# One mean product per norm, and cross attention's output product in three rounded products

**Profiler page.** One profiled execution on the slowest core, in us unless ns is written; L12 is line 12 of the kernel. 1 busy time (PEld: TensorE's weight loads), 2 busy tenths in 40 slices (PEclk: granted clock), 3 DMA queues, 4 the chain that ended last, 5 costly groups with the idle time before them and its releaser, 6 DMA issues.

```text
span 3812.6 us, 48709 instructions
## 1 busy us (share of the span) xinstructions
PE 3723.8 (98%) x19696; PEld 2915.2 (76%) x19696; DVE 2060.8 (54%) x3220; ACT 1437.8 (38%) x2373; POOL 87.0 (2%) x135
## 2 busy tenths in 40 slices
PE   7999999999999999999999999999999999999999
PEld 6787888888866657887777687688877766877887
DVE  4554464554543346556986444643379664455334
ACT  4333332222345433334344453422234445443222
POOL 0000000000000000001000000000010000000000
PEclk9999999999999999999999999999999999999999
DMA  6322534333210023333222122333332212323331
GB/s 208 115 78 61 160 105 123 95 117 105 73 46 21 26 72 100 93 96 108 96 86 78 56 92 96 89 94 97 89 112 92 78 56 94 105 67 100 100 100 56
DMA packets 395116, 346.16 MB, mean 91 GB/s; under 512 B 11984, under 2 KB 357584, under 8 KB 394768
## 3 DMA queue, kind: packets, MB, share of 16 engines
q1 hardware_dynamic: 387936, 321.71, 27.6%
q0 software_dynamic: 6960, 21.34, 2.0%
HBM read 330.96 MB, written 2.10 MB: 87 GB/s over the span
## 4 chain that ended last, share of the span: by engine, by line
PE 85%; DVE 7%; ACT 4%; issue 2%; DMA 1%; POOL 1%; DVEq 0%; ACTq 0%; POOLq 0%
PE ps L488 54%; PE ps L499 5%; PE ps L501 4%; PE ps L500 4%; DVE WL L426 1%; PE ps L2610 1%; PE ps L2632 1%; PE ps L839 1%; PE ps L2205 1%; PE ps L2192 1%; ACT WH L418 1%; DMA arena_m<-arena_m 1%; PE ps L721 1%; PE ps L3356 1%; PE ps L3357 1%
## 5 line engine op out<-in xcount | busy, mean ns | idle before, releaser
L426 DVE TENSOR_TENSOR WL<-ring,WH 128x2048 fp32r<-128x2048 f32 (+2 forms) x239 | 492.9, 2062 | 313.2 <-ACT WH L418 313.0
L418 ACT CAST WH<-ring 128x2048 fp32r<-128x2048 f32 (+2 forms) x239 | 411.0, 1720 | 425.5 <-PE ps L488 319.7
L488 PE MATMUL ps<-MH,WH 128*128 128x512 f32 x976 | 380.0, 389 | 2.7 <-DVE WL L426 1.4
L488 PE MATMUL ps<-MH,WL 128*128 128x512 f32 x976 | 379.7, 389 | 0.0
L488 PE MATMUL ps<-ML,WH 128*128 128x512 f32 x976 | 379.7, 389 | 0.0
L488 PE MATMUL ps<-IH,WH 128*128 128x512 f32 (+1 forms) x892 | 329.6, 370 | 4.8 <-DVE X L1862 2.9
L488 PE MATMUL ps<-IL,WH 128*128 128x512 f32 (+1 forms) x892 | 326.4, 366 | 0.0
L488 PE MATMUL ps<-IH,WL 128*128 128x512 f32 (+1 forms) x892 | 325.8, 365 | 0.0
L499 PE MATMUL ps<-MH,WH 128*128 128x512 f32 x768 | 320.9, 418 | 2.4 <-DVE WL L426 2.4
L501 PE MATMUL ps<-MH,WL 128*128 128x512 f32 x768 | 301.6, 393 | 0.0
L500 PE MATMUL ps<-ML,WH 128*128 128x512 f32 x768 | 300.4, 391 | 0.0
(11 more groups left out here) (350 smaller groups left out, 6923.6 us busy)
## 6 DMA issues: line engine op xcount, KB each, us to landing
ring<-in_w_in SPq DMA_DIRECT2D x62, 1024.0 KB, 5.1
ring<-in_w_ada SPq DMA_DIRECT2D x48, 1024.0 KB, 7.8
ring<-in_ffn_w_up SPq DMA_DIRECT2D x88, 512.0 KB, 5.0
ring<-in_w_gu SPq DMA_DIRECT2D x88, 512.0 KB, 5.0
ring<-in_ffn_w_down SPq DMA_DIRECT2D x28, 768.0 KB, 4.7
ring<-in_w_down SPq DMA_DIRECT2D x28, 768.0 KB, 4.4
ring<-in_gla_w_in SPq DMA_DIRECT2D x24, 512.0 KB, 3.9
arena_m<-arena_m POOLq DMA_DIRECT2D x72, 128.0 KB, 3.0
```

Of the source, the lines that this page charges most:

```text
L418: nc.scalar.copy(split_slot(key, WH), raw_slot(key)).then_inc(act_done, mark("act", ("rounded", k)))
L426: nc.vector.tensor_tensor(split_slot(key, WL), raw_slot(key), split_slot(key, WH).bitcast(F32), ALU.subtract).then_inc(dve_done, mark("dve ...
L488: m = nc.tensor.matmul(out, l, r, start=(i == 0), stop=(i == len(pairs) - 1))
```

**Timings so far.**

| | before |
|---|---|
| time, median of 3 (lowest, highest) | 3816.22 us (3815.0, 3816.49) |
| profiled execution: its own time, its span | 3814.43 us, 3812.6 us |
| mean granted TensorE clock, share of full | 0.998 |
| PE busy | 3723.8 us (98%) |
| DVE busy | 2060.8 us (54%) |
| ACT busy | 1437.8 us (38%) |
| POOL busy | 87.0 us (2%) |
| chain that ended last | PE 85%, DVE 7%, ACT 4%, issue 2%, DMA 1%, POOL 1% |

**Task.**

```python
def rmsnorm_2(x, g):
    y = x32 * lax.rsqrt(jnp.mean(x32 * x32, axis=-1, keepdims=True) + EPS)
    return y.astype(x.dtype) * g

for l in range(DEPTH):                       # DEPTH = 2
    xn = rmsnorm_2(x, norm_mix[l])           # norm "m", follows a feed-forward down product
    ...                                      # three attentions, gates, up products
    x = x + y @ w_out[l]
    x = x + memory_cross_attention(rmsnorm_2(x, norm_cross[l]), mem_n, w_q_x[l], w_kv_x[l], w_o_x[l])
    x = x + swiglu(rmsnorm_2(x, norm_ffn[l]), w_gu[l], w_down[l])   # norm "f", follows cross attention

def memory_cross_attention(hn, mem_n, w_q, w_kv, w_o):   # 4 heads of 64, 256 keys
    ...
    o = jnp.einsum('bhqm,bmhd->bqhd', p, kv[:, :, 1]).reshape(b, s, H_X * HEAD_DIM)
    return o @ w_o                           # 512x256 by 256x1024
```

**Patch.** In the raw norms the squares of all eight slices go into one sum: GpSimd adds slices 1 to 5, VectorE 6 and 7, and one mean product stands behind the second slice (k = 1) of the raw product. In cross attention ScalarE writes the output rounded (high part), VectorE subtracts it from the PSUM tile (low part), the output weights are split like the others, and the product is made of three rounded products. The output weights thereby take the next place in the order of splits, and the split of the first feed-forward weights moves into the stage of the output product: ScalarE's part before slice 0, VectorE's before slice 1.

```diff
-                piece(("xo", l), [(0, cols(io["w_o_x_2"][l], 0, 1024))])
+                piece(("xo", l), [(0, cols(io["w_o_x_2"][l], 0, 1024))], True)
...
-        RAW_MEANS = 3
+        RAW_MEAN_AT = 1
+        POOL_SUMS = DT - 2
...
+        def by_pool(spec, i):
+
+            return raw(spec) and i < POOL_SUMS
...
-                out.append(bool(0 < n < DT - 2 and i and tiles[i - 1] == (n - 1, t0, tn)))
+                out.append(bool(0 < n < (DT if raw(spec) else DT - 2) and i and tiles[i - 1] == (n - 1, t0, tn)))
...
         def square_sum_dve(spec, i):
 
-            if i < 0 or not summed_squares(spec)[i] or raw(spec):
+            if i < 0 or not summed_squares(spec)[i] or by_pool(spec, i):
                 return
...
+            if by_pool(spec, i - 1):
+                nc.vector.wait_ge(pool_done, at(("hsq_summed", key, i - 1)))
             nc.vector.tensor_tensor(a, a, b, ALU.add).then_inc(dve_done, mark("dve", ("hsq_summed", key, i)))
...
-                if k < RAW_MEANS:
-                    mean_pe(spec, DT - RAW_MEANS + k)
+                if k == RAW_MEAN_AT:
+                    mean_pe(spec, DT - 1)
...
             if raw(spec):
+                square_sum_dve(spec, DT - 1)
                 raw_dve(spec, DT - 1)
...
+            def o_low_dve(i):
+                nc.vector.wait_ge(act_done, at((name, "oh", i)))
+                nc.vector.tensor_tensor(items[i]["low"], ps[:, ob(i), 0:P], items[i]["out"].bitcast(F32), ALU.subtract).then_inc(
+                    dve_done, mark("dve", ("free", (name, "o", i)), (name, "O_low")))
...
                 att["max_dve"](s)
                 if s > 1:
                     att["norm_dve"](s)
+                att["o_low_dve"](s)
+
+        def xo_pe(l):
+            key = ("xo", l)
+            nc.tensor.wait_ge(dve_done, at((("cross", l), "O_low")))
+            w = split_weights(key)
+            for n in range(DT):
+                m = mms3(take((key, "out", n, CTX)), [(two(w, k, 128 * n, 128 * n + 128), (XOH[:, k, :], XOL[:, k, :])) for k in range(2)])
+                m.then_inc(pe_done, mark("pe", (key, "out", n, CTX), split_used(key)))
...
-                residual_pe(("xo", l), lambda k, t0, tn: XO[:, k, :], MAIN, hnorms["f", l], [(("xo", l), 0, 8)])
+                xo_pe(l)
...
-                residual_act(hnorms["f", l])
+                residual_act(hnorms["f", l], (after(("xo", l)),))
...
-                residual_dve(("xo", l), MAIN, None, hnorms["f", l])
+                residual_dve(("xo", l), MAIN, None, hnorms["f", l], (after(("xo", l)),))
```

More of the change, by code:

```diff
@@ L156, in build @@
         stage_b = overlay("stage_b", [P, STAGE], F32, 2 * HALF)
+        stage_br = overlay("stage_br", [P, STAGE], F32R, 2 * HALF)
         inter_words = 2 * GROUP * TOK
@@ L618, in raw, with summed @@
             return spec[0] in RAW
-        def summed(spec):
-            return pool_done if raw(spec) else dve_done
+        def by_pool(spec, i):
+            return raw(spec) and i < POOL_SUMS
+        def summed(spec, i):
+            return pool_done if by_pool(spec, i) else dve_done
         def summed_squares(spec):
@@ L641, in square_act @@
             if i >= 2 and summed_squares(spec)[i - 1]:
-                nc.scalar.wait_ge(summed(spec), at(("hsq_summed", key, i - 1)))
+                nc.scalar.wait_ge(summed(spec, i - 1), at(("hsq_summed", key, i - 1)))
             elif i >= 2:
@@ L663, in square_sums_pool @@
             for i, (n, t0, tn) in enumerate(residual_tiles(spec)):
-                if summed_squares(spec)[i]:
+                if summed_squares(spec)[i] and by_pool(spec, i):
                     a, b = NSQ[:, i % 2, 0:tn], NSQ[:, 1 - i % 2, 0:tn]
@@ L712, in mean_pe @@
             if summed_squares(spec)[i]:
-                nc.tensor.wait_ge(summed(spec), at(("hsq_summed", key, i)))
+                nc.tensor.wait_ge(summed(spec, i), at(("hsq_summed", key, i)))
             else:
@@ L913, in residual_act @@
             for i, (n, t0, tn) in enumerate(residual_tiles(spec)):
-                if early and n in SPLIT_ACT_AT:
+                if n in SPLIT_ACT_AT[:len(early)]:
                     split_act(early[SPLIT_ACT_AT.index(n)])
@@ L931, in residual_dve @@
             for n in range(DT):
-                if early and n in SPLIT_DVE_AT:
+                if n in SPLIT_DVE_AT[:len(early)]:
                     split_dve(early[SPLIT_DVE_AT.index(n)])
@@ L2259, in o_act @@
             def o_act(i):
+                freed = [] if "low" in items[i] else [("free", (name, "o", i))]
                 nc.scalar.wait_ge(pe_done, at((name, "o", i)))
-                nc.scalar.copy(items[i]["out"], ps[:, ob(i), 0:P]).then_inc(act_done, mark("act", ("free", (name, "o", i)), (name, "O")))
+                nc.scalar.copy(items[i]["out"], ps[:, ob(i), 0:P]).then_inc(act_done, mark("act", (name, "oh", i), (name, "O"), *freed))
+            def o_low_dve(i):
+                nc.vector.wait_ge(act_done, at((name, "oh", i)))
+                nc.vector.tensor_tensor(items[i]["low"], ps[:, ob(i), 0:P], items[i]["out"].bitcast(F32), ALU.subtract).then_inc(
+                    dve_done, mark("dve", ("free", (name, "o", i)), (name, "O_low")))
             def at_step(f, lag):
@@ L2270, in pair_attention @@
                     "exp_act": at_step(exp_act, 0), "pt_act": at_step(pt_act, t_lag), "o_act": at_step(o_act, pv_lag),
-                    "max_dve": at_step(smax_dve, 0), "norm_dve": at_step(norm_dve_, t_lag - 1), "steps": N + pv_lag}
+                    "max_dve": at_step(smax_dve, 0), "norm_dve": at_step(norm_dve_, t_lag - 1), "o_low_dve": at_step(o_low_dve, pv_lag), "steps": N + pv_lag}
         def rope_pe(items, perm, banks=(None,)):
@@ L2779, in build @@
         XV = xa(2, CTX)
-        XO = xa(2, SEQ)
+        XOH, XOL = (stage_br[:, at_:at_ + 2 * SEQ].rearrange("p (a b) -> p a b", b=SEQ) for at_ in (xa.at, xa.at + 2 * SEQ))
+        xa(4, SEQ)
         XP = xa(4 * CTX)
@@ L3475, in cross_attention @@
                     its.append(dict(keys=CTX, bias=None, heads=(), q=XQ[:, hp, qs], k=XK[:, hp, :],
-                                    v=lambda k, hp=hp: XV[:, k, 128 * hp:128 * hp + 128], out=XO[:, hp, qs],
+                                    v=lambda k, hp=hp: XV[:, k, 128 * hp:128 * hp + 128], out=XOH[:, hp, qs], low=XOL[:, hp, qs],
                                     qk_made=[("xks", l, hp), ("xqs", l, hp)] if qt == 0 else [], v_made=None))
```

**Estimate beforehand.** TensorE, busy 98% of the span, was taken as the bound, so what counts is when it can go on. Terms: 5.2 (cross attention) + 1.2 (feed-forward norms) + 0 (mixer norms) = about +6 us, so 3822 us; range 3814 to 3829.

**Outcome.** Run time stayed within half a per cent, up by 0.24%.

| | before | after |
|---|---|---|
| median (lowest, highest) of 14 runs each | 3815.37 us (3810.55, 3816.77) | 3824.28 us (3821.34, 3825.09) |
| profiled execution, span | 3812.6 us | 3822.2 us |
| mean granted TensorE clock | 0.998 | 0.997 |
| PE busy | 3723.8 us | 3716.1 us |
| DVE busy | 2060.8 us | 2073.5 us |

The ratio is 1.0024, with a 95% interval of [1.0017, 1.0031]: 8.9 us slower, with TensorE 7.7 us less busy.

What follows compares the result with a forecast made beforehand.

Steps and rivals of the forecast that it cites:

- the steps of cross attention: Cross attention: VectorE waits each step for ScalarE's copy; four steps grow 0.5 us, tail 0.3; 2.6 us per layer, 5.2 in all.
- the mixer norms: Two mixer norms: a wait of about 1.7 us for the mean cancels the saving, net 0.
- GpSimd's sums set the pace: Feed-forward norms: GpSimd's sums pace the squares; another square and two sums of about 0.65 us must follow.
- the idle time: Feed-forward norms: TensorE arrives after 13.7 us, the mean is ready after some 19, so it idles about 5 us.
- the forecast loss of 0.6 us per layer: Output product and feed-forward norm: about 5 us idle, with 1.7 and 3.0 saved, loses 0.6 us per layer.
- The output product: Cross attention: 16 products taking 13.97 us become 48 rounded passes, about 11.0; 3.0 us less, twice, 5.9 us.
- The chances: Whole kernel: faster 0.1, within 0.2% 0.58, slower 0.32.

**Why the prediction was right.**

Forecast was 3822 us, slower by some 6; measured were 3824.28 us, slower by 8.9. The waits, their causes and the stages that grew or shrank were as forecast; one term was left out, and two were a little too large. Stage by stage, the forecast terms add up to 6.4 us; the half clock added 4.1, and the steps of cross attention and the mixer norms came out 0.9 and 0.3 lower: 9.3 us, where the times differ by 8.9.

**The main cause, outright.** In the two norms ahead of the feed-forward blocks TensorE came to the one mean product 4.91 and 4.94 us before the sum of the squares was ready, and behind that wait it ran at half clock (granted 0.51 and 0.50 in the first 3.5 us). From the raw product to the first product of normalised x these norms took 18.49 and 19.56 us in place of 13.96, +10.1 us together. With the mean product moved behind the sixth raw slice, and nothing else altered, they took 13.99 and 13.97 us and the kernel 3816.33 us, which can't be told from the kernel before (3814.43 us in that series, ratio 1.0004 [0.9994, 1.0014]).

**Why the sum is late.** The prediction said that GpSimd's sums set the pace. ScalarE squares a slice only when GpSimd has added the one before, and in the kernel before GpSimd's sums start 2.07 us apart, 2.09 after; five of them, then square, sum, square, sum. The mean was forecast ready some 19 us after the output product starts: it began 18.80 us (2431.81 - 2413.01) after it. TensorE's own work up to there was forecast at 13.7 us: it fell idle after 13.89 (18.80 less the wait of 4.91). So the idle time came out as said. Most of the loss comes with the cross attention part. With that part alone, three mean products as before, TensorE waited 3.08 and 3.03 us, for a sum of only six squares, and the kernel took 3822.02 us, 7.6 above the kernel before (1.0023 [1.0013, 1.0032]). With the mean product changed alone it waited 1.25 us, the two norms took 13.74 and 13.72 us, and the time did not move (1.0001 [0.9992, 1.0011]). Only both together made the wait of 4.9 us. Of the 3.66 us between the waits of 1.25 and 4.91, 2.85 come from TensorE being there earlier (it fell idle 16.74 us after the output product's start with the mean changed alone, 13.89 with both) and 0.81 from the sum being ready later (17.99 against 18.80). In the trace that lies behind the 2.28 us of weight split on VectorE that now stand before slice 1; no run moved the split alone.

**The term left out: the clock.** The prediction counted the idle time and let TensorE go on at full pace. From the mean product to the first product of normalised x the changed kernel takes 10.69 and 11.74 us in its profiled execution; with the mean changed alone, for the same instructions, 9.16 and 9.17. The half clock (granted 0.51 and 0.50) thus cost 1.5 us in layer 0 and 2.6 us in layer 1, 4.1 together: the forecast loss of 0.6 us per layer, output product and raw product taken together, became 2.1 and 3.1. That is all by which these two stages exceed the forecast; with it the sum would have been about 10 us. The size is not fixed: with VectorE's subtraction a step later, and nothing behind the steps altered, the same stretch took 11.62 us in layer 0.

The Trainium skill, "TensorE: Matmul & The Clock Gate", Part 1, says that TensorE's clock has two levels, 1.2 and 2.4 GHz, and goes to the lower after idling. The rows agree on the levels (0.51 and 1.00 of full) and on idling ahead of the fall; that not every wait is followed by one, the last section shows.

**The steps of cross attention.** The prediction put 2.6 us on each layer, because VectorE would wait in every step for ScalarE's copy; its own parts, four steps of 0.5 and a tail of 0.3, add up to 2.3. Measured from the first maximum to the output product: +2.15 and +2.19. Its estimate of 0.25 us for the subtraction was close: 0.29 us. With the subtraction one step later, the maxima came at the old pace (14.30 us from first to last, not 16.12) and the kernel took 3819.64 us, 5.2 above the kernel before in place of 8.9: the wait was the cause, not the subtraction itself.

**The output product.** Forecast 3.0 us less per layer, measured 2.41 and 2.47. The rest appears in the stage behind: the first raw slice took 1.78 us (2422.99 to 2424.77) behind the full-precision products and takes 1.36 us (2424.01 to 2425.37) behind rounded ones. Both together give 2.8 to 2.9 us: the term was right, 0.4 us of it come up in the next stage.

The Trainium skill, "FP8 and Floating Point Precision", TensorE Precision Notes, counts four passes for true FP32. The trace agrees closely: 0.86 us for one full-precision product against 0.227 us from start to start of a rounded one (2426.51 - 2424.01 over eleven), 3.8 times.

**The mixer norms.** Forecast: the saving of two products is cancelled by a wait of 1.7 us. Measured: waits of 1.38 and 1.31 us, and -0.12 and -0.20 us in all.

**The chances.** They leaned on the two results nearest the sum of 6 us: within 0.2%, 0.58, and slower, 0.32. The measured 0.24% (interval 0.17 to 0.31) lies just beyond 0.2%, in the less likely of the two. With the clock in the sum it would have been the likelier.

**What to carry to other kernels.**

When a TensorE stage is made shorter, compare its new length with the slowest chain that runs beside it: here the first sum starts 5.9 us into the stage, five sums stand 2.09 us apart, and two squares and two sums follow: 18.8 us, beside 13.9 us of products. A product that gathers a whole chain belongs as late in the in-order queue as the one who needs its result allows: four slices later nothing waited in front of it, and the wait for the norm behind it was 2 us. Where the sum says that TensorE will idle, add what the lower clock may take behind it (1.5 to 2.6 us for each wait of 4.9 us here); and on VectorE put an operation that needs another engine's fresh result a step later.

**What had not been expected of the hardware.**

The length of a wait alone does not tell whether the clock falls. In the changed kernel waits of 4.91 and 4.94 us were followed by a granted clock of 0.51 and 0.50; in the profiled execution with the cross attention part alone, waits of 3.08 and 3.03 us were followed by 1.00. Yet with the mean product moved later, a wait of 2.01 us in layer 1 was followed by 0.50 and one of 2.04 us in layer 0 by 1.00, and in the kernel before, at a place that the change does not touch, a wait of 1.69 us (up to 2987.43) was followed by 0.50 for 3.3 us. What decides it stays open here. Nor does the layer decide how long the low clock lasts: for the same instructions layer 0 took 10.69 us in the changed kernel and 11.62 us with VectorE's subtraction a step later, layer 1 11.74 and 11.72.

The scatter of one kernel's times goes with the same clock. Of the 31 runs of the kernel before in the series of the experiments, those with a mean granted clock of 0.999 or more took 3809.90 to 3813.95 us, those with 0.998 or 0.997 took 3813.97 to 3817.21 us.

A full-precision product in front of a rounded one misleads the eye. The rounded product behind a mean (L698) is recorded 0.63 us from the next (2428.23 to 2428.86), where rounded products among themselves are 0.23 apart. But it is also recorded 0.4 us early: in the kernel before, from a mean to the second rounded product behind it 1.09 us pass (2424.77 to 2425.86), which is the 0.86 of two full-precision passes 0.43 us apart and the ordinary 0.23. The change of type costs nothing of its own.

VectorE's subtraction for the raw low part (L688) took 1.25 us where a GpSimd sum ran beside its first 0.7 us (from 2427.86; the sum ended at 2428.55), and 0.74 us (2430.23) where none did. The Trainium skill, "SBUF — State Buffer", Who interferes with whom, says that a VectorE instruction with two SBUF inputs contends with a GpSimd instruction that reads SBUF; the two rows agree.
